# Casting every pass's weights from the float32 input, without a bfloat16 copy in DRAM, with the margin zeros stored in the gated product

### What does this kernel compute?

```python
def mixer_layer(x, prev_a, prev_b, ...):        # applied DEPTH = 2 times, D = 1024
    h = rmsnorm(x, norm_g)
    a_b, a_c, a_x, a_z, b_in, b_z, c_u, c_v, c_z, g_a, g_b, g_c = split(h @ w_in)
    y_a = a_b * dwconv3(a_c * a_x) * silu(a_z)
    glu = b_in[..., :W_B] * sigmoid(b_in[..., W_B:])
    y_b = silu(layernorm(dwconv31(glu) + conv_b_b)) * silu(b_z)
    y_c = gelu(c_u) * (w_s @ layernorm(gelu(c_v)) + b_s) * silu(c_z)   # 128-row chunks
    m = sum(sigmoid(g_k + gate_b[k]) * (y_k @ w_branch[k]) for k in range(3))
    return x + m @ w_out
```

### Which lines change?

1. *Weights.* All blocks of all passes are in `cast`: POOL loads and casts each from `wblk`. The tensor `wbf`, SP's `back` with its 68 stores, SP's 204 loads and the waits on them go. POOL's `rest` walks through its steps in every pass.
2. *Margin zeros.* The four SP stores go. In the first tile of a sequence DVE clears 32 columns in front of the gated product (`GH`), writes all prompt products 32 columns further in, and `store_gl` stores the last 30 of the cleared columns with the tile. That is 8 memsets in each of four passes.
3. *The sample's cache.* The copy of `cb` to `gls` is issued for layer l at the beginning of POOL's `glu` of that layer's sample pass, with a semaphore for each layer; layer 0's stands where both stood, behind the first six blocks.
4. *First rows.* Rows 0 to 4 get places in `co`, rows 5 to 8 in `yb`. ACT scales row 4 before it issues the loads of rows 5 to 8, and issues those only when ring item 0, the first weight block, has landed. DVE's wait for row 4's buffer goes.

```diff
+GH = 32
...
-    wbf = nc.dram_tensor("wbf", [DEPTH, NBLK, 128, 4096], BF16, kind="Internal").ap()
...
-        cast = {witem[P.i, key] for P in passes if P.i < DEPTH for key in BIDX}
+        cast = {witem[P.i, key] for P in passes for key in BIDX}
...
-        R0 = [prow(i) for i in (0, 2, 4, 6, 15, 2, 4, 6)] + [yb[:, 1, 0:4, :].rearrange("p c n -> p (c n)").bitcast(F32)]
+        ybf = yb[:, :].rearrange("p t c n -> p (t c n)").bitcast(F32)
+        R0 = ([co[:, 1, 2 * i:2 * i + 2, :].rearrange("p c n -> p (c n)") for i in range(4)]
+              + [co[:, 0, 0:2, :].rearrange("p c n -> p (c n)")] + [ybf[:, 1024 * i:1024 * i + 1024] for i in range(4)])
...
             first_rows((0, 1, 2, 3), 0)
+            first_rows((4,), 1)
+            e.wait_ge(*landed(0).at(0))
             for n in range(5, 9):
                 seg, s = P0.rows[n]
-                if n < 8:
-                    pseg, psr = P0.rows[n - 4]
-                    e.wait_ge(*a_row.at(0, pseg.k, psr)) if (n - 4) % 2 == 0 else e.wait_ge(*v_row.at("x", n - 4))
                 e.dma_start(out=R0[n], in_=xsrc(P0, seg, s)).then_inc(*d_row[n].land("first", n))
-            first_rows((4,), 1)
...
-                        elif P.i == 0 and t2 in (15, 16):
-                            e.wait_ge(*a_row.at(0, "s", 0))
...
-                            e.tensor_tensor(out=tb(seg, t2)[:, 0:NT], in0=aa, in1=tv(seg, t1), op=ALU.mult).then_inc(*v_glu.up(P.i, seg.k, j, "gl"))
+                            gl, g0 = tb(seg, t2), 0 if seg.smp else GH
+                            if not seg.smp and tile_i(P, seg) == 0:
+                                e.memset(gl[:, 0:GH], 0.0)
+                            e.tensor_tensor(out=gl[:, g0:g0 + NT], in0=aa, in1=tv(seg, t1), op=ALU.mult).then_inc(*v_glu.up(P.i, seg.k, j, "gl"))
...
-            if n in PREV and PREV[n] in cast:
-                e.wait_ge(*d_wb[SLOT[n]].at(PREV[n]))
...
         def store_gl(e, P, seg, j):
             k = gl_slot(seg.T if not seg.smp else 0, j)
-            gl = tb(seg, GL[k])[:, 0:seg.NT]
+            gl = tb(seg, GL[k])
             e.wait_ge(*v_glu.at(P.i, seg.k, j, "gl"))
             if seg.smp:
-                dst = gls.ap()[P.l, j][:, KB - 1:KB - 1 + SAMP]
+                src, dst = gl[:, 0:SAMP], gls.ap()[P.l, j][:, KB - 1:KB - 1 + SAMP]
             else:
                 ti = tile_i(P, seg)
-                dst = glp.ap()[P.l, P.q, j][:, KB - 1 + ti * TS_:KB - 1 + ti * TS_ + TS_]
-            e.dma_start(out=dst, in_=gl).then_inc(*d_gls[P.sq][k].land(P.i, seg.k, j))
+                c0 = KB - 1 if ti else 0
+                src, dst = gl[:, GH - KB + 1 + c0:GH + TS_], glp.ap()[P.l, P.q, j][:, ti * TS_ + c0:ti * TS_ + KB - 1 + TS_]
+            e.dma_start(out=dst, in_=src).then_inc(*d_gls[P.sq][k].land(P.i, seg.k, j))
...
             def glu(P):
                 du = 0
+                if P.smp:
+                    e.dma_start(out=gls.ap()[P.l][:, :, 0:KB - 1], in_=cb_in[P.l]).then_inc(*d_cb[P.l].land())
...
             def rest(P):
-                if P.smp:
-                    for T, grp in enumerate(P.groups):
...
-                                for jj in range(4):
-                                    due(m_mg.tick.get((P.i, grp[-1].k, 4 * h + jj, k3, "r"), 0))
+                for T, grp in enumerate(P.groups):
...
+                            for jj in range(4):
+                                due(m_mg.tick.get((P.i, grp[-1].k, 4 * h + jj, k3, "r"), 0))
...
-            for l in range(DEPTH):
-                e.dma_start(out=gls.ap()[l][:, :, 0:KB - 1], in_=cb_in[l]).then_inc(*d_cb.land())
...
                 for seg in P.groups[T]:
                     if seg.smp:
-                        e.wait_ge(*d_cb.at())
-                    elif tile_i(P, seg) == 0:
-                        e.wait_ge(*d_z.at(l, P.q))
+                        e.wait_ge(*d_cb[l].at())
...
-                    elif n not in cast:
-                        slot_ready(e, n)
-                        if R.i < 2 * DEPTH:
-                            m = witem[R.l, key]
-                            e.wait_ge(*d_wb[SLOT[m]].at(m))
-                        e.dma_start(out=wring[:, SLOT[n], :], in_=wbf[R.l, BIDX[key]]).then_inc(d_w[SLOT[n]].sem, 16)
...
-            def back(P, *keys):
-
-                for key in keys if P.i < DEPTH else ():
-                    n = witem[P.i, key]
-                    e.wait_ge(*landed(n).at(n))
-                    e.dma_start(out=wbf[P.l, BIDX[key]], in_=wring[:, SLOT[n], :]).then_inc(*d_wb[SLOT[n]].land(n))
...
-                        if T == 0 and jj == 0:
-                            back(P, ("bg", h), ("ba", h))
...
                         if P.i == 0 and du == 0:
                             e.dma_start(out=chal_a[:, :].rearrange("p l c n -> p l (c n)"), in_=ca_in.rearrange("l p n -> p l n")).then_inc(*d_ca.land())
-                            e.wait_ge(*p_set.at("zero"))
-                            for l in range(DEPTH):
-                                for q in range(n_seq):
-                                    dst = bass.AP(glp, (l * n_seq + q) * NCH * 128 * GROW, [[GROW, 128], [128 * GROW, NCH], [1, KB - 1]])
-                                    src = zhal[:, :].rearrange("p (c n) -> p c n", c=NCH)[:, :, 0:KB - 1]
-                                    e.dma_start(out=dst, in_=src).then_inc(*d_z.land(l, q))
...
-                        if T == 0 and j % 4 == 0:
-                            back(P, ("bz", j // 4))
...
                     for k3 in range(3):
-                        back(P, ("g%d" % k3, h), ("r%d" % k3, h))
```

More of the change, by code:

```diff
@@ L176, in build_program @@
         d_wc = [sig("d_wc%d" % i) for i in range(NSLOT)]
-        d_wb = [sig("d_wb%d" % i) for i in range(NSLOT)]
         d_gls = {q: [sig("d_gl_%s%d" % (q, i)) for i in range(7)] for q in ("sp", "pool")}
@@ L181, in build_program @@
         d_pc, d_wq, d_cw, d_ws, d_bs, d_ca = sig("d_pc"), sig("d_wq"), [sig("d_cw%d" % i) for i in range(2)], sig("d_ws"), sig("d_bs"), sig("d_ca")
-        d_z, d_cb, d_gf, d_bc, d_nv = sig("d_z"), sig("d_cb"), sig("d_gf"), sig("d_bc"), sig("d_nv")
+        d_cb, d_gf, d_bc, d_nv = [sig("d_cb%d" % i) for i in range(DEPTH)], sig("d_gf"), sig("d_bc"), sig("d_nv")
         d_nb, d_na, d_nbs, d_nas = sig("d_nb"), sig("d_na"), sig("d_nbs"), sig("d_nas")
@@ L1411, in rest @@
             def rest(P):
[L1412 to L1427 removed]
+                for T, grp in enumerate(P.groups):
+                    for j in range(NCH):
+                        due(m_bz.tick.get((P.i, grp[-1].k, j), 0))
+                for seg, s in P.rows:
+                    due(m_cv.tick.get((P.i, seg.k, s), 0))
+                for h in range(2):
+                    for f in ("u", "z"):
+                        for T, grp in enumerate(P.groups):
+                            for jj in range(4):
+                                due(m_uz.tick.get((P.i, grp[-1].k, 4 * h + jj, f), 0))
+                for h in range(2):
+                    for k3 in range(3):
+                        for T, grp in enumerate(P.groups):
+                            for jj in range(4):
+                                due(m_mg.tick.get((P.i, grp[-1].k, 4 * h + jj, k3, "r"), 0))
                 for n in range(len(P.rows)):
@@ L1551, in branch_a @@
                     for ka, kb in (("ac", "ax"), ("az", "ab")):
-                        back(P, (ka, h), (kb, h))
                         for T, grp in enumerate(P.groups):
@@ L1563, in gate_b @@
                     for j in range(NCH):
-                        if T == 0 and j % 4 == 0:
-                            back(P, ("bz", j // 4))
                         due(m_bz.tick.get((P.i, grp[-1].k, j), 0), P)
             def v_rows(P):
-                back(P, ("cv", 0), ("cv", 1))
                 if P.smp:
@@ L1582, in branch_c @@
                     for f in ("u", "z"):
-                        back(P, ("c" + f, h))
                         for T, grp in enumerate(P.groups):
@@ L1637, in outp @@
             def outp(P):
-                back(P, ("o", 0), ("o", 1))
                 N = len(P.rows)
```

12 lines of the change are left out of this document (removed).

### What did one profiled run look like?

How to read it: one execution, slowest core, us unless ns; L and a number is a source line. 1 busy time by engine, 2 the same in 40 slices (tenths; PEclk the granted TensorE clock), 3 DMA queues, 4 the chain that set the end, 5 groups by cost and what they waited for, 6 DMA issues and landing times.

```text
span 4386.0 us, 71654 instructions; the slowest of 8 cores (4347.8 to 4386.0 us)
## 1 busy us (share of the span) xinstructions
PE 4210.7 (96%) x24899; PEld 1969.2 (45%) x25332; DVE 2071.4 (47%) x3246; ACT 1555.8 (35%) x2563; POOL 209.4 (5%) x533
## 2 busy tenths in 40 slices
PE   4999998899999999999999999999999999999998
PEld 2444444444444444444444444444444444444443
DVE  2465433564354643355444553447434554346444
ACT  2226222254252442325242262324424262232622
POOL 0010000100000000100001000010001000010000
PEclk7799999999999999999999999999999999999999
DMA  9677548786465422453145521444125532245212
GB/s 172 162 175 183 135 98 224 186 172 166 113 220 146 125 77 77 157 147 115 68 149 154 155 82 68 157 130 141 64 92 189 144 120 77 93 152 151 101 68 92
DMA packets 197007, 580.74 MB, mean 132 GB/s; under 512 B 39120, under 2 KB 109232, under 8 KB 153136
## 3 DMA queue, kind: packets, MB, share of 16 engines
q1 hardware_dynamic: 171552, 461.71, 34.1%
q0 software_dynamic: 23872, 109.98, 12.1%
q10 hardware_dynamic: 1232, 4.46, 0.4%
HBM read 519.30 MB, written 128.29 MB: 148 GB/s over the span
## 4 chain that ended last, share of the span: by engine, by line
PE 87%; DMA 4%; issue 3%; DVE 2%; ACT 2%; SPq 2%; DVEq 0%; ACTq 0%; POOLq 0%
PE ps L415 72%; PE ps L502 5%; PE ps L421 5%; PE ps L660 3%; DMA tmp_t<-xp 1%; DMA cwd<-co 1%; SPq L1544 1%; PE ps L516 1%; DMA yp<-tmp_t 1%; PE ps L610 1%; PE ps L435 0%; PE ps L515 0%; DMA glp<-tmp_t 0%; ACT ya L932 0%; ACT ya L919 0%
## 5 line engine op out<-in xcount | busy, mean ns | idle before, releaser
L415 PE MATMUL ps<-hT,wring 128*128 128x512 bf16 x11998 | 2766.8, 383 | 65.1 <-issue 11.5
L415 PEld LDWEIGHTS ps<-hT,wring 128*128 128x128 bf16 x12288 | 1187.3, 98 | 1465.8 <-issue 140.0
L1242 DVE TENSOR_TENSOR tmp_t<-ps,tmp_t 128x512 f32<-128x512 f32 (+1 forms) x432 | 276.3, 640 | 796.8 <-PE ps L415 759.1
L905 ACT ACTIVATE tmp_t<-ps,pc 128x512 f32<-128x512 f32 (+1 forms) x432 | 277.2, 645 | 968.7 <-PE ps L415 965.7
L792 ACT ACTIVATE tmp_t<-ps 128x512 f32<-128x512 f32 (+1 forms) x288 | 154.5, 549 | 406.3 <-PE ps L415 394.3
L502 PE MATMUL ps<-wring 128*32 128x512 bf16 (+1 forms) x4608 | 246.5, 368 | 20.0 <-DVE smp L1067 10.4
L415 PE MATMUL ps<-co,wring 128*128 128x512 bf16 x1022 | 241.8, 379 | 0.1
L415 PE MATMUL ps<-yb,wring 128*128 128x512 bf16 x1012 | 241.3, 379 | 0.6
L415 PE MATMUL ps<-ya,wring 128*128 128x512 bf16 x994 | 239.4, 379 | 1.6
L1028 DVE TENSOR_TENSOR tmp_t<-ps,tmp_t 128x512 bf16<-128x512 f32 (+1 forms) x144 | 90.3, 637 | 295.7 <-PE ps L415 276.6
L757 ACT ACTIVATE tmp_t<-co 128x512 bf16<-128x512 f32 x128 | 79.9, 625 | 422.5 <-DVE co L1053 422.5
(11 more groups left out here) (156 smaller groups left out, 3312.9 us busy)
## 6 DMA issues: line engine op xcount, KB each, us to landing
wring<-wbf SPq DMA_DIRECT2D x204, 1024.0 KB, 5.7
wring<-wblk POOLq DMA_DIRECT2D x68, 1024.0 KB, 13.0
wbf<-wring SPq DMA_DIRECT2D x68, 1024.0 KB, 12.9
wring<-glp SPq DMA_DIRECT2D x384, 135.0 KB, 4.1
wring<-cwd SPq DMA_DIRECT2D x128, 256.0 KB, 5.2
tmp_t<-xp SPq DMA_DIRECT2D x56, 512.0 KB, 5.5
wring<-glp SPq DMA_DIRECT2D x128, 134.8 KB, 4.6
tmp_t<-x SPq DMA_DIRECT2D x32, 512.0 KB, 5.3
```

The source lines that it names most:

```text
L415: ins = e.matmul(out, lhsT=wk(slot, kk, jj * 128), rhs=rhs[:, kk, 0:n], start=(kk == 0), stop=(kk == 7))
L905: e.activation(out=tv(seg, t), in_=bank_ap(BANK[kg, P.i, seg.k, j], seg.NT), func=AF.Sigmoid, bias=pcol(l, j, R_GB + k3)).then_inc(*a_mg.u ...
L1242: e.tensor_tensor(out=tv(seg, TV if k3 else m), in0=pr, in1=tv(seg, t1), op=ALU.mult).then_inc(*v_mg.up(P.i, seg.k, j, k3, "t"))
```

### How fast was the old version?

| what | us |
|---|---|
| median of 3 runs (lowest to highest) | 4387.76 (4377.27 to 4642.22) |
| the profiled execution: its own time | 4387.57 |
| its span on core 6, the slowest | 4386.0 |
| spans of cores 2, 4, 0 and 7 | 4373.8, 4372.3, 4368.3, 4366.2 |
| spans of cores 5, 3 and 1 | 4355.1, 4355.3, 4347.8 |
| PE busy on core 6 | 4210.7 (96%) |
| DVE and ACT busy | 2071.4 (47%), 1555.8 (35%) |
| DMA queues: plain q1, casting q0 | 34.1% and 12.1% of 16 engines |
| read from and written to HBM | 519.30 MB and 128.29 MB |

### Faster or slower?

The kernel needs nearly the same time, 0.47% less.

| | before | after |
|---|---|---|
| median of the runs measured side by side | 4377.3 us (7 runs) | 4358.3 us (7 runs) |
| ratio, 95% interval | 1 | 0.9953 (0.9937 to 0.997) |
| profiled execution, and its slowest core | 4387.6 us, core 6 | 4358.2 us, core 3 |
| HBM read, written | 519.3 and 128.3 MB | 733.2 and 57.0 MB |

The change saves 19 us, 0.5%. A second measurement of the same kernel gave 0.9963 (0.993 to 0.9995). In some executions one half of the chip is disturbed and takes longer; the ratios leave these out, and as the kernel before itself moved between 4378 and 4391 us (means) from one measurement to the next, ratios are what is compared from here on.

A forecast was written before the change was run, and what follows sets the result against it. PE was taken as busy for 4210.7 of 4386.0 us, with gains only in the start and around the first two passes. Terms -30 - 12 - 5 + 16 = -31 against 4387.6 gave 4356 us, range 4326 to 4392.

The forecast's parts named there:

- Part 1: Start of pass 0: without the margin-zero stores on SP, PE's later half begins at 83.6, not 113.9; -30 us.
- Part 2: Boundary of pass 0 to 1: 68 write-back stores to wbf gone, -12 us; inside the passes nothing.
- Part 4: PE's granted clock at 50 to 150 us: a shorter standstill gives back a part, -5 us.
- S: Time at which SP gets past its wait at the first conv load, 87.0 before; forecast 63, bounds 50 and 75.
- the second half: Second half of the first pass (pass 0) on PE, begun at 113.9 before; forecast to start at 83.6.
- rival (b): Start not won: SP stands at the first conv load for the sample cache copy until 75 or more; 4373 us, chance 0.15.
- Part 3: First rows in their own places, rows 5 to 8 waiting for the first weight block: hidden, 0 us.
- Part 5: Margin cleared by 32 memsets on DVE, 5.8 us in all, hidden behind PE: 0 us.
- Part 6: Six later passes with casting loads: row loads land later at layer boundaries; +16 us, bounds 0 and +45.
- Rival (c): Five boundaries from pass 2 on cost more than the start gives: +55 against -47, 4396 us; chance 0.11.
- Rival (a): Layer boundaries cost nothing, as row loads leave the queue with weights ahead of them; 4335 to 4341 us, chance 0.17.
- Rival (d): Steady passes: casts on eight cores land later than their 56 us of cover; 4416 us at 10 a pass, chance 0.07.

The follow-up runs named there:

- run 1: Kernel before with only the margin zeros changed (DVE clears 32 columns, four SP stores gone): 0.9955 of the kernel before, some 20 us less.
- run 3: Changed kernel with the 68 write-back stores of 1 MB to wbf in passes 0 and 1 put back: 1.0031 of the kernel before.
- run 5: Changed kernel with the layer 0 sample cache copy issued ahead of the first six casts instead of behind them: 0.9955 of the kernel before.
- Run 4: Changed kernel without ACT's wait for the first weight block ahead of its loads of rows 5 to 8: 0.9949 of the kernel before.
- run 9: Changed kernel with the casts for the two blocks freed at the merge's end held until output row 5 is stored: 0.9896 of the kernel before.
- run 7: Changed kernel with four casts at the start, the fifth and sixth only after the second conv weight store landed: 0.9938 of the kernel before.
- run 2: Kernel before with only the weights changed (casts in every pass, no wbf or write-back; zeros stay on SP): 0.998, some 9 us less.

### Why was the prediction right or wrong?

**The total.** 4356 was forecast, 4358.3 measured, well inside 4326 to 4392. The gain forecast was 31 us and the gain measured 19. So the nearness of the time is in part luck: a base that was 10 us too high and a gain that was 12 us too large cancel. The base was the profiled execution of before, 4387.6 against the seven-run median of 4377.3. The likely reason is that its core 6, with core 7 beside it, worked at a granted clock of 0.81 from 120 to 220 us, in which core 3 had 1.00; that core ended 12 us after the next one. Core 6:

```profile
120.00:220.00 100.00, 98.98 (x801) 45.43 (x808) 42.59 (x81) 22.50 (x51) 10.91 (x31) 0.81 0.72 172
```

From the seven-run median the forecast's -31 would have ended at 4346, 12 us too low. The table of means says which term that was. Up to pass 1's output parts 1, 2 and 4 together were to give 47 us and gave 43 (1229.5 to 1186.4); the later passes were to cost 16 and cost 28. The first sum is near for a second piece of luck: within it part 1 was too large and part 2 too small by about the same.

**Part 1 (zeros leave SP, -30).** The place and the sums hold for the whole change: S forecast 63, measured 62.85 and 60.9; from S to the second half 20.6 forecast, measured 23.2 and 21.6, so that it starts at 86.0 and 82.5 where 83.6 was forecast; the gap of 27.8 is 14.0, where "gone or under 10" was forecast. But the step gave all of it to the zeros. The zeros alone bring S to 74.0 and 70.9 and the second half to 98.6 and 96.8, some 20 us in the time and 11 in the mean of the cores (run 1). The rest of the move, 10 to 14 us, belongs to the write-backs, as putting them back shows (run 3): the sum of engine work that gave S (six casts and nine row loads) had left out the two write-backs without a word, and so counted their going as part 1. That the first landing hangs on the store and not on the cache copy is shown by run 5, so rival (b) is out.

**Part 2 (no write-back, -12).** Mis-sized, the largest error. "Inside the passes this gives nothing" was argued from PE's single wait for a block, but the two write-backs issued between 21 and 30 us, and the pair at 79, delay stores that PE waits for indirectly: 11 us at the start. At the boundary of pass 0 to 1 the forecast was 12 and putting them back costs 17.6 (27.5 less 9.9). In all 30 to 34 us (run 3). In the comparison of core 3 alone the boundary seems to give only 5 us (15.2 to 9.9), since part 1 by itself makes it worse (25.4) before part 2 cures it.

**Part 3 (0).** No cost or gain was seen. Run 4 shows it for the wait; for the new places it was not tried.

**Part 4 (clock, -5).** The granted clock rose in the two stretches of the earlier trace rows, on core 6 from 0.61 and 0.75 to 0.76 and 1.00, on core 3 from 0.66 and 0.90 to 0.76 and 0.93. What this is worth by itself was not measured. The cap from the next cores that the forecast set did bind: with core 6's slow stretch gone, the cores that were 12 and 14 us shorter than it set the base.

**Part 5 (0).** No run shows a cost: the memset of the margin takes 0.09 us.

**Part 6 (+16).** The mechanism is right and shown by run 9: on core 3 row 2 comes late by 7.1 to 8.3 us on DVE at the three boundaries from layer 0 to 1 (6 to 8 was forecast; on cores 6 and 7 the longest wait for a row is 3.2 to 6.2), it lands 13.7 us after its issue at the boundary shown (12 to 15), PE waits 4.3 to 5.6 there (4.1), the DMA share is 0.55 (0.59), and no block is waited for. This is the mis-sized term: 28 us in the mean of the cores, and 36 on core 3, which was the slowest. Three things were too small. At the boundaries from layer 1 to the next pair the forecast was 1 us each; PE waits 2.0 and 2.5 on core 3 there. The one from pass 1 to 2 was not in the sum, and PE waits 5.9 us there (2.8 before). And the clock was given 2 us for all gaps, where on core 3 its falls come to some 14 (2.5 on core 6, which is most of what these two cores differ by in these passes). The waits from 1300 on, 18 to 19 us, had hidden this; run 9's ratio, 25 to 29 us better, and the table of means have it.

Rival (c), the boundaries costing more than the start gives, did not come, but the error lay in its direction.

Rival (a) read the Trainium skill's rule ("DMA: Bandwidth & Descriptors", section "Queues, rings and completion order") that engines take turns between queues packet by packet, so that row loads would be rid of the two loads ahead of them in their own queue. The trace speaks against the hoped-for gain: a row load in a queue of its own, beside two casts, came 7.3 us late, and not late at all with the casts 25 us later (they moved from 3 us ahead of the first row's addition to 22 behind it, run 9). Rival (d), a steady stall, is out: from 1300 on no block was late, nor when held for five output rows.

### What carries over to other kernels?

Ask of each transfer that goes what landed behind it, and count the small stores: here an engine at the end of the chain waited for a 0.25 MB store, and putting the 1 MB stores back cost 11 us at the start, 9 of them for two stores 20 us ahead of it, against 11 to 17 for the stall that the profile named. When a load becomes dearer, look at what else is issued in the same few microseconds, not only at the average share of the DMA engines: holding two casts per pass back by five output rows gave back 21 of the 28 us that 204 dearer loads had cost. Try the parts of a change by themselves: here the zeros alone were worth as much as all of it, and the casts paid only once their order was changed. Measure what a pass takes, and not only how long PE stood in it, since the clock that falls after a wait costs as well. And take the base of a forecast from the median of the runs, with the profiled execution's own disturbance read off its clock first.

### What did the runs show of the hardware that was not expected?

- A store of 0.25 MB took 20.6 us to land beside six casts, 28.0 with two 1 MB stores besides, and 8.5 us with four casts (runs 3 and 7, kernel after).
- Stores of 60-byte rows held SP's queue while casts and loads filled the engines (DMA share 1.00 and more from 40 to 70 us, core 6 of before): the four zero stores took 37.3 and 32.5 us of issue with the write-backs (cores 6 and 3 of before), 25.2 and 23.3 us without them (run 2).
- After a wait of 4.5 and 5.6 us PE's granted clock was 0.83 and 0.75 in the next 10 us, and on core 3 of the kernel after such falls cost some 14 us in six passes that lose some 23 to idle time (estimates from slices of 10 us); core 6 of the same execution lost 2.5.
- In every profile one core of each pair (0 and 1, 2 and 3, 4 and 5, 6 and 7) is shorter than the other, by 17 to 21 us before and 13 to 22 after, and which one it is changes from run to run. With the casts held (run 9) the differences are 9 to 16 us. Before, 14 to 17 us of it have arisen by pass 1's output. The cause was not looked for.
